# A hybrid recurrence and retention encoder block: the backward scan of the retention states runs inside the projections, and the output weights are split in the retention stage

**Trace summary.** The page is one execution under the profiler, slowest core; times in us unless marked ns, Lnnn a source line. Parts: engine busy times, 40 slices in busy tenths (PEclk is TensorE's granted clock), DMA queues, the critical chain, the costliest instruction groups (busy, mean ns, idle before and its releaser), DMA issues.

```text
span 2496.7 us, 40291 instructions
## 1 busy us (share of the span) xinstructions
PE 2248.5 (90%) x15677; PEld 2081.6 (83%) x15677; DVE 1251.6 (50%) x1480; ACT 923.5 (37%) x1135; POOL 810.5 (32%) x883
## 2 busy tenths in 40 slices
PE   5997899999954799997089999999999999999994
PEld 5897687877753688886089999999999999999994
DVE  5321242524437456664745555555555555556564
ACT  4211435362523122222134444444444444445453
POOL 1000000000012677772363244443243443245343
PEclk9998999999975899998589999999999999999997
DMA  7743677767566445553346566766566766568893
GB/s 243 219 125 116 243 257 247 254 243 262 183 226 208 136 151 169 170 167 106 105 151 199 181 193 206 208 205 198 180 192 207 208 204 198 180 192 272 270 291 110
DMA packets 357611, 491.47 MB, mean 197 GB/s; under 512 B 25527, under 2 KB 282637, under 8 KB 355488
## 3 DMA queue, kind: packets, MB, share of 16 engines
q1 hardware_dynamic: 339344, 428.10, 52.6%
q0 software_dynamic: 14736, 49.81, 8.5%
q10 hardware_dynamic: 3456, 12.58, 1.4%
HBM read 388.52 MB, written 101.93 MB: 196 GB/s over the span
## 4 chain that ended last, share of the span: by engine, by line
PE 45%; DMA 2%; issue 1%; POOL 1%; ACT 1%; DVE 1%; ACTq 0%; DVEq 0%; POOLq 0%
PE p_U L72 7%; PE p_G L72 7%; PE p_U L73 7%; PE p_U L74 7%; PE p_G L74 7%; PE p_G L73 7%; PE p_Y L1990 2%; PE p_X L1980 1%; DMA p_raw<-in_w_down 1%; PE p_X L1966 1%; DMA out<-p_prow,p_oidx 0%; DMA p_xf<-s_acc 0%; ACT p_w_hi L1728 0%; ACT p_junk L1753 0%; POOL s_acc L2120 0%
## 5 line engine op out<-in xcount | busy, mean ns | idle before, releaser
L1808 DVE TENSOR_TENSOR p_w_lo<-p_raw,p_w_hi 128x2048 fp32r<-128x2048 f32 x189 | 433.9, 2296 | 236.2 <-ACT p_w_hi L1728 236.2
L1728 ACT CAST p_w_hi<-p_raw 128x2048 fp32r<-128x2048 f32 x189 | 360.4, 1907 | 3.7 <-DMA p_raw<-in_w_down 3.7
L72 PE MATMUL p_G<-p_x_hi,p_w_hi 128*128 128x258 f32 x1024 | 292.2, 285 | 1.4 <-DVE p_x_lo L1812 1.4
L2050 POOL TENSOR_SCALAR p_hot<-lane,q_t 86x96 bf16<-86x96 f32 x366 | 293.0, 817 | 0.0
L72 PE MATMUL p_U<-p_x_hi,p_w_hi 128*128 128x258 f32 x1024 | 291.3, 284 | 0.0
L74 PE MATMUL p_G<-p_x_hi,p_w_lo 128*128 128x258 f32 x1024 | 289.8, 283 | 0.0
L73 PE MATMUL p_G<-p_x_lo,p_w_hi 128*128 128x258 f32 x1024 | 289.4, 283 | 0.0
L74 PE MATMUL p_U<-p_x_hi,p_w_lo 128*128 128x258 f32 x1024 | 288.7, 282 | 0.0
L73 PE MATMUL p_U<-p_x_lo,p_w_hi 128*128 128x258 f32 x1024 | 288.5, 282 | 0.0
L72 PE MATMUL p_ps<-p_w_hi,p_t_hi 128*128 128x512 f32 x544 | 224.3, 412 | 27.3 <-DVE p_w_lo L663 16.9
L2120 POOL DMA_INDIRECT s_acc<-p_ys,p_idx x45 | 75.2, 1670 | 472.9 <-DVE p_ys L1881 463.5
(11 more groups left out here) (304 smaller groups left out, 5268.3 us busy)
## 6 DMA issues: line engine op xcount, KB each, us to landing
p_raw<-in_w_gate SPq DMA_DIRECT2D x64, 1024.0 KB, 5.0
p_raw<-in_w_up SPq DMA_DIRECT2D x64, 1024.0 KB, 5.1
p_raw<-in_w_down SPq DMA_DIRECT2D x64, 1024.0 KB, 6.7
p_t_hi<-s_ht SPq DMA_DIRECT2D x68, 512.0 KB, 3.5
p_t_lo<-s_ht SPq DMA_DIRECT2D x68, 512.0 KB, 4.8
s_zq<-p_zs SPq DMA_DIRECT2D x68, 256.0 KB, 4.9
s_ht<-p_t_hi SPq DMA_DIRECT2D x17, 512.0 KB, 5.3
s_ht<-p_t_lo SPq DMA_DIRECT2D x17, 512.0 KB, 6.2
```

The costliest lines, as they stand in the source:

```text
L72: pe.matmul(out, a_hi, b_hi, start=start, stop=False)
L1728: act.copy(w_hi[i % 3][:], raw[:, i % 4]).then_inc(s["w_hi"], 1)
L1808: dve.tensor_tensor(w_lo[i % 3][:], raw[:, i % 4], f(w_hi[i % 3][:]), ALU.subtract).then_inc(s["w_lo"], 1)
L2050: pool.tensor_scalar(hot[:, m, :], lane[:, 0:SG], q_t[:, at_, m % 3:m % 3 + 1], None, ALU.is_equal).then_inc(s["hot"], 1)
```

**Timings so far.**

| what | value |
|---|---|
| time, median of 3 runs | 2505.23 us (2500.68 to 2509.4) |
| time of the profiled execution | 2498.52 us |
| its span | 2496.7 us |
| TensorE busy | 2248.5 us, 90% of the span |
| VectorE, ScalarE, GpSimd busy | 1251.6, 923.5, 810.5 us |
| granted TensorE clock, mean | 0.942 of full speed |
| moved by DMA | 491.47 MB, mean 197 GB/s |

**Reference program.**

```python
qh = _rotary(heads(q), pos) * (RET_HEAD_DIM ** -0.5)
kh = _rotary(heads(k), pos)
vh = heads(v)
...
chunk_decay = jnp.exp(log_g * CHUNK)
u_fwd = jnp.einsum('bhncd,bhnce->bhnde', kc * pos_decay(CHUNK - 1.0 - idx), vc)
u_bwd = jnp.einsum('bhncd,bhnce->bhnde', kc * pos_decay(idx), vc)
state_fwd = _exclusive_chunk_states(u_fwd, chunk_decay, False)
state_bwd = _exclusive_chunk_states(u_bwd, chunk_decay, True)
o = (o
     + jnp.einsum('bhncd,nbhde->bhnce', qc * pos_decay(idx + 1.0), state_fwd)
     + jnp.einsum('bhncd,nbhde->bhnce', qc * pos_decay(CHUNK - idx), state_bwd))
...
y = jnp.concatenate([y_lru, y_ret], axis=-1)
return jnp.einsum('btc,cd->btd', y, w_out)
```

**Modification.** The four parts are done in the order k, v, q, g, and each from the last tile to the first; the loop over the parts is written out. In the k part GpSimd rotates each tile, and the rotated k is stored. In the v part the rotated k is loaded again, GpSimd scales v and fades the state, TensorE forms the products of a tile two slots after its projection, and VectorE adds them to the state one slot later; each state is stored to memory. The arrays m of the recurrence share their memory with y_hi and y_lo. `retention_back` is gone. The retention stage loads a state with each tile, and loads its tables and the output weights itself; ScalarE and VectorE split the weights in its first step.

```diff
-def heads_and_recurrence(nc, sem, io, dr, rstd_lru):
+def heads_and_recurrence(nc, sem, io, dr, rstd_lru, down):
...
+    K_, V_, Q_, G_ = range(4)
+    COLUMN = {Q_: 0, K_: 1, V_: 2, G_: 3}
...
-        r, i_, m, a = ([mem.sb(f"p2_{x}{d}", [P, TP]) for d in range(2)] for x in "rima")
+        r, i_, a = ([mem.sb(f"p2_{x}{d}", [P, TP]) for d in range(2)] for x in "ria")
+        y_hi, y_lo = mem.sb("p2_y_hi", [P, TP], F32R), mem.sb("p2_y_lo", [P, TP], F32R)
+        m = [f(y_hi[:]), f(y_lo[:])]
         y = i_[1]
-        y_hi, y_lo = mem.sb("p2_y_hi", [P, TP], F32R), mem.sb("p2_y_lo", [P, TP], F32R)
+        rope, k_rot, k_tmp = [mem.sb(f"p2_rope{b}", [P, 192]) for b in range(2)], [mem.sb(f"p2_k_rot{b}", [P, HALF]) for b in range(2)], mem.sb("p2_k_tmp", [P, HALF])
+        kr, vb, state = ([mem.sb(f"p2_{x}{b}", [P, HALF]) for b in range(2)] for x in ("kr", "vb", "state"))
+        faded = mem.sb("p2_faded", [P, HALF])
         w = [[mem.sb(f"p2_w{d}{x}", [P, P]) for x in range(2)] for d in range(2)]
...
-        Z, G, S = ps[0:3], ps[3:6], ps[6]
+        Z, G, S, B = ps[0:3], ps[3:6], ps[6], ps[7]
...
-            for n in range(NT):
-                slot(0, n, True, False)
-            with eng.Fori(1, LT - 1) as j:
+            for j in range(LT):
                 for n in range(NT):
-                    slot(j, n, False, False)
-            for n in range(NT):
-                slot(LT - 1, n, False, True)
+                    slot(j, n, j == 0, j == LT - 1)
+
+        def tile(n):
+
+            return NT - 1 - n
+
+        def stored_z(eng, j, n):
+
+            b = n % R
+            stores = users[b] * max(j - 1, 0) + (n // R if j else 0)
+            wait(eng, z_st[b], 16 * stores)
+            if j == K_:
+                wait(eng, s["k2"], n - R + 1)
+            elif j == V_:
+                wait(eng, s["k2"], NT)
+                wait(eng, s["vb"], n - R + 1)
+            elif j == Q_ and n < R:
+                wait(eng, s["vb"], last_user[b] + 1)
...
-                    sp.dma_start(f(t_hi[b][:].rearrange("p k t -> p (k t)")), dr["ht"][n, 0]).then_inc(t_ld[b], 16)
-                    sp.dma_start(f(t_lo[b][:].rearrange("p k t -> p (k t)")), dr["ht"][n, 1]).then_inc(t_ld[b], 16)
+                    sp.dma_start(f(t_hi[b][:].rearrange("p k t -> p (k t)")), dr["ht"][tile(n), 0]).then_inc(t_ld[b], 16)
+                    sp.dma_start(f(t_lo[b][:].rearrange("p k t -> p (k t)")), dr["ht"][tile(n), 1]).then_inc(t_ld[b], 16)
...
                 def store_z(j, n):
-                    sp.dma_start(dr["zq"][j, n], zs[n % R][:]).then_inc(z_st[n % R], 16)
+
+                    b = n % 2
+                    if j == K_:
+                        wait(sp, s["k3"], n + 1)
+                        sp.dma_start(dr["k"][tile(n)], k_rot[b][:]).then_inc(k_st[b], 16)
+                    else:
+                        sp.dma_start(dr["zq"][COLUMN[j], tile(n)], zs[n % R][:]).then_inc(z_st[n % R], 16)
+
+                def load_rope(n):
+                    wait(sp, s["k2"], n - 1)
+                    sp.dma_start(rope[n % 2][:], io["c_rope"][tile(n)]).then_inc(rope_ld[n % 2], 16)
+
+                def load_k(n):
+                    b = n % 2
+                    wait(sp, k_st[b], 16 * (n // 2 + 1))
+                    wait(sp, s["bmm"], n - 1)
+                    sp.dma_start(kr[b][:], dr["k"][tile(n)]).then_inc(kr_ld[b], 16)
+
+                def store_state(n):
+                    wait(sp, s["up"], n + 1)
+                    sp.dma_start(dr["back"][tile(n)], state[(n + 1) % 2][:]).then_inc(b_st[(n + 1) % 2], 16)
...
+                    if j == K_ and n + 1 < NT:
+                        load_rope(n + 1)
+                    if j == V_:
+                        if n == 0:
+                            sp.dma_start(dr["back"][NT], state[0][:]).then_inc(b_st[0], 16)
+                        load_k(n)
+                        if n >= 4:
+                            store_state(n - 4)
+                    if j == Q_ and n < 4:
+                        store_state(NT - 4 + n)
...
+                pool.memset(state[0][:], 0.0).then_inc(s["cst"], 1)
                 pool.memset(ss[:], 0.0).then_inc(s["sinit"], 1)
+                pool.wait_ge(s["dn"], 16)
+                for n in range(NT):
+                    b = n % 2
+                    wait(pool, s["ev"], n + 1)
+                    wait(pool, rope_ld[b], 16 * (n // 2 + 1))
+                    wait(pool, k_st[b], 16 * (n // 2))
+                    wait(pool, s["k3"], n)
+                    rotary_cos(pool, zs[n % R][:], rope[b][:], k_rot[b][:], s["k1"])
+                    rotary_sin(pool, zs[n % R][:], rope[b][:], k_tmp[:], s["k2"])
+                    wait(pool, s["k1"], n + 1)
+                    wait(pool, s["k2"], n + 1)
+                    pool.tensor_tensor(k_rot[b][:], k_rot[b][:], k_tmp[:], ALU.add).then_inc(s["k3"], 1)
+                for n in range(NT):
+                    b = n % 2
+                    wait(pool, s["ev"], NT + n + 1)
+                    wait(pool, s["bmm"], n - 1)
+                    pool.tensor_tensor(heads(vb[b][:]), heads(zs[n % R][:]), down[:, H:2 * H].unsqueeze(2).broadcast_to([P, H, P]), ALU.mult).then_inc(s["vb"], 1)
+                    wait(pool, s["up"], n)
+                    wait(pool, s["cst"], 10)
+                    pool.tensor_tensor(heads(faded[:]), heads(state[b][:]), down[:, 2 * H:3 * H].unsqueeze(2).broadcast_to([P, H, P]), ALU.mult).then_inc(s["fd"], 1)
...
+                def scan(n):
+
+                    b = n % 2
+                    wait(pe, kr_ld[b], 16 * (n // 2 + 1))
+                    wait(pe, s["vb"], n + 1)
+                    wait(pe, s["up"], n)
+                    for h in range(H):
+                        cols = slice(h * P, (h + 1) * P)
+                        last = pe.matmul(B[:, cols], kr[b][:, cols], vb[b][:, cols], start=True, stop=True)
+                    last.then_inc(s["bmm"], 1)
+
                 def slot(j, n, first, last):
                     project(j, n, first)
+                    if 0 <= NT * j + n - NT - 2 < NT:
+                        scan(NT * j + n - NT - 2)
...
+                    wait(act, s["st"], 32 * j)
                     wait(act, s["th"], NG_ * j + (2 * d + 1) * len(W))
-                    act.activation(m[d][:], r[d][:], ACT.Tanh, scale=cur[:, S4 + d:S4 + d + 1], bias=cur[:, S4 + d:S4 + d + 1]).then_inc(s[name, "t"], 1)
+                    act.activation(m[d], r[d][:], ACT.Tanh, scale=cur[:, S4 + d:S4 + d + 1], bias=cur[:, S4 + d:S4 + d + 1]).then_inc(s[name, "t"], 1)
...
-                    if n >= R or not first:
-                        wait(act, z_st[b], 16 * (users[b] * j + n // R))
+                    stored_z(act, j, n)
                     act.copy(zs[b][:], Z[b][:]).then_inc(s["ev"], 1)
...
-                        if not first:
-                            wait(act, s["st"], 32 * j)
-                            wait(act, s["ylo"], j)
+                        for name in DIRS:
+                            wait(act, s[name, "b"], j + 1)
                         act.activation(y_hi[:], y[:], ACT.Copy, scale=cur[:, OG:OG + 1]).then_inc(s["yhi"], 1)
...
+                def update(n):
+
+                    b = n % 2
+                    wait(dve, s["fd"], n + 1)
+                    wait(dve, s["bmm"], n + 1)
+                    wait(dve, b_st[1 - b], 16 * (n // 2 + b))
+                    dve.tensor_tensor(state[1 - b][:], faded[:], B[:], ALU.add).then_inc(s["up"], 1)
+
                 def slot(j, n, first, last):
+                    if 0 <= NT * j + n - NT - 3 < NT:
+                        update(NT * j + n - NT - 3)
...
-                        if not first:
-                            wait(dve, s["st"], 32 * j)
+                        wait(dve, s["bwd", "b"], j + 1)
...
-def output_tables(nc, ctx):
...
-def retention_back(nc, sem, io, dr, back, down, w_hi, w_lo, tables):
...
+        w_hi, w_lo = (mem.sb(f"w_out_{x}", [P, KC, D], F32R) for x in ("hi", "lo"))
+        raw, back = mem.sb("p5_raw", [P, KC, D]), [mem.sb(f"p5_back{b}", [P, HALF]) for b in range(2)]
+        intra, across, og = (mem.sb(f"t_{x}", [P, n]) for x, n in (("intra", HALF), ("across", D), ("og", HALF)))
+        g2, wr = mem.sb("t_g2", [P, D]), mem.sb("t_wr", [P, KC, E])
...
+                    sp.dma_start(back[b][:], dr["back"][n + 1]).then_inc(ld[b], 16)
...
+                for t, src in ((across, io["c_across"]), (intra, io["c_intra"]), (og, io["ret_out_g"].partition_broadcast(P)),
+                                              (g2, io["norm2_g"].partition_broadcast(P)), (wr, io["w_router"].rearrange("(k p) e -> p k e", p=P))):
+                    sp.dma_start(t[:], src).then_inc(s["tb"], 16)
...
+                    if isinstance(n, int) and n == 0:
+                        wait(pe, s["w_lo"], 4 * group + 4)
...
-                        last = pe.matmul(o, qb[:, cols(h)], back[:, n + 1, cols(h)], start=False, stop=True)
```

(151 more changed lines are left out.)

9 lines of the change are left out of this document (4 added, 5 removed).

**Outcome.** New time over old: 0.9913, so faster.

| what | before | after |
|---|---|---|
| time, median of 4 runs | 2507.32 us | 2483.43 us (2478.67 to 2485.03) |
| ratio of the two | | 0.9913, 95% interval 0.9894 to 0.9932 |
| time of the profiled execution | 2498.52 us | 2483.24 us |
| its span | 2496.7 us | 2481.4 us |
| GpSimd busy | 810.5 us | 945.4 us |

The kernel is faster by 0.9%, about 22 us by the ratio. The forecast was 2453 us, so 30 us of the expected gain are missing.

What follows compares the result with a forecast made beforehand. The prediction took TensorE to bound the retention projections. From 2505 us it took 86 for the removed pass and added 18 for state matmuls, 3 for their waits and 13 for the opening: 2453 us, range 2437 to 2474.

Steps and rivals of the forecast that it cites:

- The removed pass: Between the projections' end and the retention stage's first load: the backward scan's pass goes, 86 us of the 97 us gap removed.
- The state products on TensorE: In TensorE's full projection slots: 136 state matmuls at 131 ns each at full clock add 18 us.
- The longer opening: At the retention stage's start: weights, tables, first tiles and eight subtractions of 1.22 us add 13 us until TensorE is full.
- Their waits on loads, GpSimd and VectorE I put at 3 us: In the projections: the state matmuls' waits on loads, GpSimd and VectorE add 3 us, an estimate.
- GpSimd's rotation, three operations of 1.38 us, fits in a slot of near 7: In the projections: GpSimd's three rotation operations of 1.38 us fit in a slot of near 7 us.
- The traffic: In the v part: some 8.6 MB more move; 241 GB/s plus 70 stays just under 316 GB/s.
- The strongest way to slower: k and v parts run out of DMA or GpSimd; 34 slots stretch 2 us each, giving 2521 us; slower: 0.03.

**Why the prediction was wrong.**

The forecast was 2453 us with a range of 2437 to 2474; measured were 2483.43. The main cause of the missing 30 us: the projections grew by 49.3 us where the forecast had 21. Of the 49.3, the state products are 17. Of the other 32, about 24 stand in four slots (a slot is the time from one copy of a projected tile out of PSUM to the next): there TensorE stood idle and then worked at half clock, because GpSimd's rotation held the stores and loads in SyncE's queue, and because each new state had to wait until an older one was stored. With these two waits taken away (the stores of the rotated k issued two slots later from four buffers, and four state buffers in place of two) the same change takes 2458.24 us, and the projections grow by 22.0 us. Between the two profiled executions, where the miss is 37 us, the projections carry 28 of it.

- **The removed pass: right.** The forecast took 86 us out of the 97 between the end of the projections and the retention stage's first load; the gap went from 97.0 to 13.1 us, 83.9 less.
- **The state products on TensorE: right.** Forecast were 18 us at full clock for 136 matmuls. In the v part an ordinary slot went from 5.4 to 6.4 us, 1.0 us each, 17 times.
- **The longer opening: right, a little small.** Forecast 13 us, measured 15.2 (26.3 to 41.5 us from the stage's first load to its first W_out product). The reason was the one given, as VectorE's and GpSimd's timelines after the change show:

```profile
797.28 0.43 DVE L1363 TENSOR_SCALAR t_og<-t_og 128x512 f32<-128x512 f32 x1 [19.31 <-DMA t_wr<-in_w_router]
797.62 3.20 DVE L1317 TENSOR_TENSOR w_out_lo<-p_raw,w_out_hi 128x1024 fp32r<-128x1024 f32 x2
...
804.82 8.20 DVE L1317 TENSOR_TENSOR w_out_lo<-p_raw,w_out_hi 128x1024 fp32r<-128x1024 f32 x4
...
791.41 1.26 POOL L864 TENSOR_TENSOR p_q_rot<-p_qk,p_rope 128x512 f32<-128x512 f32 x1 [14.97 <-DMA p_vg<-s_zq]
```

  These are the end of the wait for the tables, 21 us after the stage's first load at 776.23 (forecast near 20), six of the eight subtractions of the output weights, and GpSimd's late first tile. What the forecast missed are the subtractions: the four of 804.82 took 2.05 us each and not 1.22, beside GpSimd, which worked without a break from 797.8 to 814.1.
- **"Their waits on loads, GpSimd and VectorE I put at 3 us": the step that failed.** 49.3 less 17 is 32 us. It was a guess with no row under it, and three facts went into it wrongly. First, "GpSimd's rotation, three operations of 1.38 us, fits in a slot of near 7": a slot is near 7 us in the mean of a part (118.1 us for 17), but the slots that only project take 5.4, and beside VectorE's long operations GpSimd needed 13.7 us for one tile. The 1.38 us came from a stage in which VectorE's operations took 0.7 to 1.2 us each; the k part's scans take 4.4 to 4.9. Second, SyncE was not followed in order: the store of a rotated tile waits for GpSimd, and the next projection tile's load stands behind it. In the k part two slots grew from 5.1 to 12.0 and from 5.4 to 10.1 us, and the part as a whole by 15.4 (to its last copy out of PSUM); with the stores issued two slots later, from four buffers, 13.2 of these came back. Third, with two state buffers each update waits for the store of the state of two tiles ago, which is issued late in SyncE's slot; where it held TensorE, the update started 6 us after that issue. VectorE waited 76.8 us for such stores in all, most of it off TensorE's path; the slot that TensorE felt became 13.6 us (5.1 before, and about 6.1 with the state product), and the turn from v to q 13.7 (7.8), because VectorE's split of the next weights stands behind such an update in its program. Four buffers alone gave back 5.1 and 3.1 us of these, and with the later stores too 7.1 and 10.6 us are left.
- **The traffic: not the cause.** The forecast saw 316 GB/s as full and the v part close to it. A stretch of 3 us after the change moves 427 GB/s, and with both waits taken away the kernel moves 271 GB/s over its v part, against 258 in the kernel that stalls. The bound was taken from a single window, in which the DMA engines were busy for 0.92 of the time; the kernel before already moves 427 GB/s in the 3 us from 496 on, in its own projections.
- **The strongest way to slower** named the right place, "the k and v parts run out of DMA or of GpSimd", but as a stretch of every slot. What came were four slots longer by 5 to 8 us; the term stood in the forecast as a risk and at 3 us in its sum.

Some of the miss stays unsettled. Three slots where none of the edits acts, the last one of the third part and the first and the last of the fourth, sum to 29.3 us before, 32.7 after and 27.9 with both waits taken away. The last slot shows a part of it: after the change the granted clock is 0.50 from about 754 to 760 us, and the slot takes 12.5 us; in the other two kernels the clock is 1.00 there, and it takes 9.3. In the kernel where the clock fell TensorE shows no idle time from 655 to 762 us, so a wait just ahead is not the reason; what is stays open. The two edits alone gave 33.3 us in time and 25.2 together. In the slots where they act they add up (13.2 and 9.3 us alone, 22.7 together); the rest lies outside them, and the runs of one kernel spread over 6 to 12 us.

**What to carry to other kernels.**

When work moves into the shadow of a full engine, its durations come from the new neighbours and not from the stage it left: GpSimd's rotation went from about 4 us to as much as 13.7 us a tile beside VectorE's scans. Then follow each queue in program order: a store that waits for a slow producer must not stand ahead of a load that the bounding engine needs. Here the store issued two slots later, and four buffers in place of two for it and for the states, out of memory that was idle in that part, gave back 25 us of the 30 that were missing, some 22 of them in the slots concerned, without making any instruction faster.

**What the runs showed of the hardware.**

GpSimd's instructions, however short, stretch to about the length of VectorE's when both run on two inputs in SBUF: with most columns of the rotation left out, 128x4 elements took 0.20 us alone and 4.20 to 4.36 us beside scans; 128x512 took 1.3 us alone and 5.0 to 5.4 beside them. VectorE pays less: its scans went from a mean of 4.44 to 4.71 us, its products with the gate from 2.31 to 3.15. The Trainium skill, "GPSIMD Engine Reference", section Specifications, says that GpSimd shares its SBUF interfaces with VectorE, with contention when the VectorE instruction has two SBUF inputs; the scans and products here have two, and the trace agrees.

After 4.1 us without work TensorE ran at 0.50 of its clock for some 5 us, so such a wait costs more than its own length: the slot of the k part with this wait took 12.0 us, 6.9 more than before.

The core's DMA moved 427 GB/s in a window of 3 us after the change, where its engines' share reads 1.04; the 316 GB/s that the forecast took for full was a window at 0.92. The Trainium skill, "DMA: Bandwidth & Descriptors", section Specifications, has 435 GB/s as the ceiling of the fabric. The 427 lies 2% under it; single slices of 0.4 us of the same trace read up to 495, too short to be set against a ceiling.
